# Spreading twelve product pieces over the turns of a recurrence, and writing the output operand behind them

## What was changed

The i product's eight pieces stand in turns 4, 6, 8, 10 (first 256 columns, the values of heads 0 and 1) and 19, 21, 23, 25 (the values of heads 2 and 3), the u product's four in turns 11, 13, 15, 17. The weights are streamed in that order. Pooling of group g moves from turn 18 + 2g to turn 14 + 2g. The output of a head waits only for its own half of i. Since i is now the last to read `h_hi` and `h_lo`, the pooled groups are first kept in `upad`, and the writes of heads 0, 1 and 2 and of the four groups into `h_hi` and `h_lo` stand in turns 27 to 35 (on VectorE one turn later).

```diff
@@ -308,8 +308,10 @@
         for l in range(2):
             W["keys", l] = stream(dram["w_mem_kv"][l], n_cols=D)
             W["values", l] = stream(dram["w_mem_kv"][l], n0=D, n_cols=D)
-        for n in "fgqiu":
-            W["E", n] = stream(dram["w_in_ab"], n0="uqfig".index(n) * 512, n_cols=512)
+        W["E", "i"] = []
+        for n, first, n_cols in (("f", 0, 512), ("g", 0, 512), ("q", 0, 512), ("i", 0, 256), ("u", 0, 512), ("i", 256, 256)):
+            ids = stream(dram["w_in_ab"], n0="uqfig".index(n) * 512 + first, n_cols=n_cols)
+            W["E", n] = W["E", "i"] + ids if n == "i" else ids
         W["E", "o"] = stream(dram["w_out_ab"])
 
         def attention_weights(l):
@@ -840,22 +842,22 @@
         N_LV = len(REC_LEVELS) + 1
         REC_ITEMS = [(hd, lv) for hd in range(REC_HEADS) for lv in range(N_LV)]
 
+
         N_TURNS = len(REC_ITEMS) + 4
-        I_FROM, U_FROM = 4, 12
+        I_TURNS, U_TURNS = (4, 6, 8, 10, 19, 21, 23, 25), (11, 13, 15, 17)
+        PIECE_TURNS = sorted(I_TURNS + U_TURNS)
+
+        UNIT_PIECE = (3, 3, 4, 5, 6, 7, 11, 11)
+        HEAD_FINALS, POOL_FINALS = {27: 0, 28: 1, 35: 2}, {29: 0, 30: 1, 31: 2, 32: 3}
 
         def pool_at(n, delay):
 
-            g = (n - 18 - delay) // 2
+            g = (n - 14 - delay) // 2
             return [g] if (n - delay) % 2 == 0 and 0 <= g < 4 else []
 
         def rec_units(n):
 
-            if n < I_FROM:
-                return 2 * W["E", "i"][0] + AHEAD - 1
-            if n < U_FROM:
-                return 2 * W["E", "i"][(n - I_FROM) // TT] + AHEAD - ((n - I_FROM) % TT == 0)
-            return 2 * W["E", "u"][0] + min(n - U_FROM, 4) + AHEAD
-
+            return 2 * W["E", "i"][0] + 3 - (n < 5) + sum(PIECE_TURNS[j] < n for j in UNIT_PIECE)
 
         def pe_even():
             ready = h_ready(EM)
@@ -871,13 +873,14 @@
                 if lv == 0:
                     turns = pe_rec_keys(hd)
                     outputs = pe_rec_output(hd - 1) if hd else iter(())
-                next(i_product if n < U_FROM else u_product, None)
+                if n in PIECE_TURNS:
+                    next(i_product if n in I_TURNS else u_product)
                 for g in pool_at(n, 1):
                     bank, empty = banks.take("pooled", g)
                     pe.wait_ge(empty, at("pool_mean", g), at("pool_w_landed"))
                     pe.do.matmul(bank, pool_w[:, g * P:(g + 1) * P], dve_tmp.tile("pool_mean", g), start=True, stop=True
                                  ).then_inc(*pe.sig("pooled", g))
-                    banks.give(("pooled", g), ("mixed_low", EM, g))
+                    banks.give(("pooled", g), ("pooled_kept", g))
                 bank, empty = banks.take("pairs", hd, lv)
                 left, right = (e_k[:, hd, :], e_q[:, hd, :]) if lv == 0 else [factor.tile("factor", hd, lv)] * 2
                 pe.wait_ge(empty)
@@ -922,7 +925,7 @@
         def pe_rec_output(hd):
             j = hd % 2
             o, empty = banks.take("rec_out", hd)
-            pe.wait_ge(empty, at("pairs_kept", hd, N_LV - 1), at("rec_v", 1, 3))
+            pe.wait_ge(empty, at("pairs_kept", hd, N_LV - 1), at("rec_v", hd // 2, 3))
             for tk in range(TT):
                 cur = slice(tk * P, (tk + 1) * P)
                 vh = e_v[:, tk, hd * P:(hd + 1) * P]
@@ -973,16 +976,22 @@
                         act.wait_ge(act.last)
                         act.do.activation(s, s, ACT.Exp, scale=-1.0).then_inc(*act.sig("decay_exp", hd, lv))
                 act_split(rec_units(n))
-                if I_FROM <= n < U_FROM:
-                    i, tk = (n - I_FROM) // TT, (n - I_FROM) % TT
+                if n in I_TURNS:
+                    i, tk = I_TURNS.index(n) // TT, I_TURNS.index(n) % TT
                     act.wait_ge(at("product", (EM, "i"), i, tk), at("token_root_kept", EM))
                     act.do.activation(e_v[:, tk, i * 256:(i + 1) * 256],
                                       banks.tile("product", (EM, "i"), i, tk)[:, 0:256], ACT.Identity,
                                       scale=token_root[:, tk:tk + 1]).then_inc(*act.sig("rec_v", i, tk))
                 for g in pool_at(n, 2):
-                    act.wait_ge(at("pooled", g), at("product", (EM, "u"), 3))
-                    act.do.activation(h_hi[:, g, :], banks.tile("pooled", g), ACT.Identity, scale=col("pool_scale", g)
-                                      ).then_inc(*act.sig("mixed_high", EM, g))
+                    act.wait_ge(at("pooled", g))
+                    act.do.activation(upad[:, g, POOL_PAD:], banks.tile("pooled", g), ACT.Identity,
+                                      scale=col("pool_scale", g)).then_inc(*act.sig("pooled_kept", g))
+                if n in HEAD_FINALS:
+                    act_rec_final(HEAD_FINALS[n])
+                if n in POOL_FINALS:
+                    g = POOL_FINALS[n]
+                    act.wait_ge(at("pooled_kept", g), at("product", (EM, "i"), 1, 3))
+                    act.do.copy(h_hi[:, g, :], upad[:, g, POOL_PAD:]).then_inc(*act.sig("mixed_high", EM, g))
                 if n >= 4:
                     hd, lv = REC_ITEMS[n - 4]
                     if lv == 0:
@@ -994,6 +1003,7 @@
                         run(outputs)
                         run(keys)
             run(act_rec_output(REC_HEADS - 1))
+            act_rec_final(REC_HEADS - 1)
             act_close(EM, W["E", "o"])
 
         def act_decay():
@@ -1041,9 +1051,10 @@
             act_tmp.give(("square", ("rec", hd), 0), ("summed", ("rec", hd), 0))
             act_warm()
             act_root(("rec", hd), 0, NORM_EPS, rec_root)
-            yield
-            act.wait_ge(at("rec_gated", hd), at("product", (EM, "u"), 3))
-            act.do.copy(h_hi[:, 4 + hd, :], s).then_inc(*act.sig("mixed_high", EM, 4 + hd))
+
+        def act_rec_final(hd):
+            act.wait_ge(at("rec_gated", hd), at("product", (EM, "i"), 1, 3))
+            act.do.copy(h_hi[:, 4 + hd, :], e_q[:, hd, :]).then_inc(*act.sig("mixed_high", EM, 4 + hd))
 
         def dve_even():
             dve.wait_ge(kv_home(1))
@@ -1114,16 +1125,20 @@
                     if lv == N_LV - 1:
                         run(outputs)
                         run(keys)
-                if 0 <= n - U_FROM < 4:
-                    dve_scaled((EM, "u"), [n - U_FROM], lambda c: upad[:, c, POOL_PAD:])
+                if n in U_TURNS:
+                    dve_scaled((EM, "u"), [U_TURNS.index(n)], lambda c: upad[:, c, POOL_PAD:])
                 for g in pool_at(n, 0):
                     dve_pooling(g)
-                for g in pool_at(n, 2):
+                if n - 1 in HEAD_FINALS:
+                    dve_rec_final(HEAD_FINALS[n - 1])
+                if n - 1 in POOL_FINALS:
+                    g = POOL_FINALS[n - 1]
                     dve.wait_ge(at("mixed_high", EM, g))
-                    dve.do.scalar_tensor_tensor(out=h_lo[:, g, :], in0=banks.tile("pooled", g),
-                                                scalar=col("pool_scale", g), in1=h_hi[:, g, :].bitcast(F32),
-                                                op0=ALU.mult, op1=ALU.subtract).then_inc(*dve.sig("mixed_low", EM, g))
+                    dve.do.tensor_tensor(h_lo[:, g, :], upad[:, g, POOL_PAD:], h_hi[:, g, :].bitcast(F32), ALU.subtract
+                                         ).then_inc(*dve.sig("mixed_low", EM, g))
+            dve_rec_final(2)
             run(dve_rec_output(REC_HEADS - 1))
+            dve_rec_final(REC_HEADS - 1)
             dve_close(EM)
 
         def dve_decay(c):
@@ -1211,8 +1226,10 @@
                                         op1=ALU.mult).then_inc(*dve.sig("rec_scaled", hd))
             dve.wait_ge(dve.last)
             dve.do.tensor_tensor(s, s, e_gate[:, hd, :], ALU.mult).then_inc(*dve.sig("rec_gated", hd))
+
+        def dve_rec_final(hd):
             dve.wait_ge(at("mixed_high", EM, 4 + hd))
-            dve.do.tensor_tensor(h_lo[:, 4 + hd, :], s, h_hi[:, 4 + hd, :].bitcast(F32), ALU.subtract
+            dve.do.tensor_tensor(h_lo[:, 4 + hd, :], e_q[:, hd, :], h_hi[:, 4 + hd, :].bitcast(F32), ALU.subtract
                                  ).then_inc(*dve.sig("mixed_low", EM, 4 + hd))
 
         def pool_even():
```

More of the change, by code:

```diff
@@ L111 @@
                      "rec_gated rec_key rec_qd rec_scaled rec_state rec_tail rec_tail_diff clipped gated",
-    "act_even_done": "bounded gate_abs gate_exp bound_exp decay_exp gate_sigmoid key_sigmoid lb_exp rec_kT rec_lead rec_tail_exp rec_v soft",
+    "act_even_done": "pooled_kept bounded gate_abs gate_exp bound_exp decay_exp gate_sigmoid key_sigmoid lb_exp rec_kT rec_lead rec_tail_exp rec_v soft",
     "dve_rw_done": "one_minus a_turned_kept ahat bhat conv_centered conv_in conv_normed conv_pad conv_scaled conv_silu conv_tap "
```

## What the kernel has to compute

```python
def even_mixer(h, w_in, pool_w, pool_scale, lb, out_gain, w_out):
    z = h @ w_in
    u, q, fz, i, g = jnp.split(z, cuts, axis=-1)          # 512 columns each
    pooled = causal_multiscale_pool(u.reshape(B_, S_, POOL_GROUPS, POOL_GROUP_DIM))
    a_out = jnp.einsum('bsgc,gcd->bsgd', pooled, pool_w).reshape(B_, S_, POOL_WIDTH) * pool_scale
    fz32 = jnp.clip(fz.astype(jnp.float32), -GATE_CLIP, GATE_CLIP)
    logf = jax.nn.log_sigmoid(fz32) + jnp.log1p(lb * jnp.exp(-fz32))
    k = (1.0 - lb) * jax.nn.sigmoid(-fz32)
    o = hgrn2_chunkwise(hs(q), hs(k), hs(i), hs(logf))    # 4 heads of 128; i holds the values
    o = rmsnorm(o, out_gain) * jax.nn.silu(hs(g))
    return jnp.concatenate([a_out, o.reshape(B_, S_, REC_WIDTH)], axis=-1) @ w_out
```

## Where the time went without the edit

| what | value |
|---|---|
| median of 3 runs | 4066.32 us |
| the profiled execution's own time, its span | 4060.72 us, 4059.4 us |
| TensorE, VectorE, ScalarE, GpSimd busy in the span | 90%, 52%, 35%, 37% |
| chain of waits that ended last, by engine | TensorE 74%, VectorE 16%, ScalarE 4% |
| mean granted TensorE clock | 0.949 |
| turns 4 to 35 on TensorE and VectorE | from about 226 us, last masked copy starts at 368.4 us |
| pairs groups of two turns with an i piece, on the chain | start at 251.90 us and 255.66 us |
| VectorE is about to write the last pooled group (L1123, on the chain) | 346.25 us |
| pairs masked copy (L1171), one | 0.73 us |
| one matmul of a piece: i (256 columns), u (512 columns), mean as recorded | 0.28 to 0.29 us, 0.40 to 0.41 us |

### Its profile

One profiled execution on the slowest core, in us unless ns is written; L12 is line 12 of the kernel. 1 busy time (PEld: TensorE's weight loads), 2 busy tenths in 40 slices (PEclk: granted clock), 3 DMA queues, 4 the chain that ended last, 5 costly groups with the idle time before them and its releaser, 6 DMA issues.

```text
span 4059.4 us, 50035 instructions
## 1 busy us (share of the span) xinstructions
PE 3650.7 (90%) x19310; PEld 2966.7 (73%) x19310; DVE 2122.4 (52%) x4445; ACT 1421.4 (35%) x2076; POOL 1485.3 (37%) x724
## 2 busy tenths in 40 slices
PE   4986889999999899979885798789999999999998
PEld 4875667887767578857773487668878888888885
DVE  2265446555445374245767329999973332323334
ACT  3544433334334332234323332234433323322232
POOL 5742224444223234333210143222234454454452
PEclk8998999999999999989876899899999999999999
DMA  4520114443212134222000123335563544445441
GB/s 158 176 76 32 63 52 156 135 146 104 71 55 94 51 117 133 93 73 81 27 2 21 52 94 117 96 117 184 205 213 128 166 145 145 156 137 164 140 157 56
DMA packets 298042, 445.39 MB, mean 110 GB/s; under 512 B 8144, under 2 KB 219088, under 8 KB 295760
## 3 DMA queue, kind: packets, MB, share of 16 engines
q1 hardware_dynamic: 278640, 371.22, 28.0%
q0 software_dynamic: 19168, 70.98, 5.4%
HBM read 383.45 MB, written 58.72 MB: 109 GB/s over the span
## 4 chain that ended last, share of the span: by engine, by line
PE 74%; DVE 16%; ACT 4%; issue 3%; POOL 1%; DMA 1%; DVEq 0%; POOLq 0%; ACTq 0%; SPq 0%
PE bank L438 21%; PE bank L440 20%; PE bank L439 20%; PE bank L2576 3%; PE bank L519 2%; DVE arena_rw L2110 2%; POOL split_low L424 1%; DVE arena L2657 1%; PE bank L1629 1%; PE bank L1653 1%; DVE arena L2659 1%; DVE arena L2663 1%; PE bank L1287 1%; PE bank L1914 1%; DVE arena L2661 1%
## 5 line engine op out<-in xcount | busy, mean ns | idle before, releaser
L424 POOL TENSOR_TENSOR split_low<-weights,split_high 128x1024 fp32r<-128x1024 f32 x554 | 1343.7, 2432 | 2219.1 <-ACT split_high L416 2211.0
L438 PE MATMUL bank<-normed_high,split_high 128*128 128x512 f32 x2480 | 990.2, 399 | 76.1 <-issue 38.8
L439 PE MATMUL bank<-normed_low,split_high 128*128 128x512 f32 x2480 | 974.6, 393 | 0.0
L440 PE MATMUL bank<-normed_high,split_low 128*128 128x512 f32 x2480 | 974.1, 393 | 0.0
L416 ACT CAST split_high<-weights 128x1024 fp32r<-128x1024 f32 x554 | 574.4, 1047 | 677.1 <-PE bank L440 577.0
L438 PEld LDWEIGHTS bank<-normed_high,split_high 128*128 128x128 f32 x2480 | 472.1, 190 | 185.8 <-issue 52.8
L438 PE MATMUL bank<-hidden_high,split_high 128*128 128x512 f32 x1536 | 600.9, 391 | 7.2 <-ACT hidden_high L2652 4.8
L440 PE MATMUL bank<-hidden_high,split_low 128*128 128x512 f32 x1536 | 599.1, 390 | 0.0
L439 PE MATMUL bank<-hidden_low,split_high 128*128 128x512 f32 x1536 | 599.0, 390 | 0.0
L439 PEld LDWEIGHTS bank<-normed_low,split_high 128*128 128x128 f32 x2480 | 472.6, 191 | 99.1 <-issue 3.1
L440 PEld LDWEIGHTS bank<-normed_high,split_low 128*128 128x128 f32 x2480 | 471.2, 190 | 100.8
(11 more groups left out here) (385 smaller groups left out, 4254.8 us busy)
## 6 DMA issues: line engine op xcount, KB each, us to landing
weights<-in_w_ff SPq DMA_DIRECT2D x64, 1024.0 KB, 5.4
weights<-in_peer_u SPq DMA_DIRECT2D x64, 1024.0 KB, 5.9
weights<-in_peer_v SPq DMA_DIRECT2D x64, 1024.0 KB, 5.0
gate_table<-arena SPq DMA_DIRECT2D x16, 2048.0 KB, 7.7
gates<-gate_table POOLq DMA_DIRECT2D x32, 1024.0 KB, 9.8
weights<-in_cond_w SPq DMA_DIRECT2D x24, 1024.0 KB, 5.3
early_table<-branch SPq DMA_DIRECT2D x72, 256.0 KB, 2.1
lates<-early_table POOLq DMA_DIRECT2D x18, 1024.0 KB, 11.2
```

Source lines behind the costliest of these rows:

```text
L424: pool.do.tensor_tensor(lo, raw_unit(u), hi.bitcast(F32), ALU.subtract).then_inc(*pool.sig("split_low", u))
L438: pe.do.matmul(o, ah, bh, start=first, stop=False)
L439: pe.do.matmul(o, ah, bl, start=False, stop=False)
L440: return pe.do.matmul(o, al, bh, start=False, stop=last)
```

## Forecast, written ahead of the run

Bounds: TensorE in turns 4 to 15, a TensorE-VectorE loop to 25, VectorE to 35. Terms gave 119 us against 142.5, 23 us less; minus 3 us for clock, 20 us reach the end: 4046 us, 8 in 10 between 4034 and 4059.

## On the chip

Change in run time: -0.34%.

The kernel after takes 4051.47 us (median of 7 runs, 4048.89 to 4054.56) where the kernel before took 4065.56 us in the same comparison (7 runs): a ratio of 0.9966, 95% interval 0.9954 to 0.9977, or 14 us less. The forecast was 4046 us. The profiled execution took 4048.89 us, its span is 4047.6 us, and the mean granted clock is 0.951.

What follows compares the result with a forecast made beforehand.

Steps and rivals of the forecast that it cites:

- The first turns: Turns 4 to 10 of the first layer's recurrence take 19 us, turns 11 to 14 with two u pieces 16 us.
- The pooling loop: Turns 15 to 21: about 43 us; the 12 us loop for two turns stays, only its low-clock part shrinks.
- Turns 22 to 25: These turns of the first layer's recurrence were forecast to take 11 us.
- the last ten, 25 us with the operand writes: Turns 26 to 35, VectorE-bound at 2.3 us a turn before, take 25 us including the operand writes moved there.
- the forecast's terms for the stretch: Terms for turns 4 to 35, with 5 us of lead-in: 119 us against 142.5 before, 23 us less.
- The clock: In turns 4 to 35, 3 us taken off the 23 us saving for pieces at a lower clock.
- the strongest way to the other side: Clock 0.57 to 0.8 throughout, about 40 us more for pieces, exponentials held back: about 4080 us; slower had 0.05.
- The operand writes: Writes that now stand in the last ten turns, counted within their 25 us.

## Review

### Why the prediction was right, and which term was too small

The forecast was 4046 us, 20 us less; measured are 4051.47 us, 14 us less, inside the range of 4034 to 4059 us. The main cause is the one it named: twelve pieces of the i and u products that had stood packed in turns 4 to 15, with VectorE idle, now run while VectorE works. With the pieces packed again, pooling back in its old turns and every other part of the change kept, the kernel took 4061.72 us, 1.0001 of the time before (0.9990 to 1.0011). With the pieces spread and only the pooling put back it took 4055.56 us, 0.9976 (0.9966 to 0.9985), against 0.9966 for the whole change. Between these two kernels only the places of the pieces differ.

Point by point:

- The first turns. It was said that turns 4 to 14 would end 40 us after 226 us. The masked copy of turn 14 starts at 267.29 us, 41.3 us after. Right within 1.3 us.
- The pooling loop. It was said that the loop between a pool mean on VectorE and its matmul on TensorE stays, with pieces of the products below it, 43 us for turns 15 to 21. It took 45.8 us. The loop stayed for two of the four groups only. The pooled matmuls of the first two stand behind u pieces, wait for no pool mean and take 1.10 and 1.12 us at a granted clock of 1.00. Those of the last two wait 7.0 and 5.4 us and take 2.08 us each, at a granted clock of 0.50 and 0.55, as all four did before (1.96 to 2.07 us). The i piece before the third is done long before the pool mean: TensorE still stood still for 7.0 us behind it. In all its wait for pool means went from 23.5 to 12.4 us.
- Turns 22 to 25: 11 us forecast, 11.5 us measured.
- **The term that was mis-sized** is "the last ten, 25 us with the operand writes". They took 31.2 us, 6.2 of the 10.8 us by which the forecast's terms for the stretch (119 us in all) fell short of the 129.8 us measured. First, the base was wrong: their length before had been read as 2.3 us a turn from one window in which VectorE was 9.75 us of 10 busy. From turn 25's masked copy at 339.64 us to turn 35's at 368.43 us it was 28.8 us, 2.9 us a turn, and VectorE was busy for 22.4 of 28.9 us there; the chosen window was a denser part. Second, the change itself brought two of GpSimd's low parts of the output's weights into these turns: one VectorE subtraction took 2.24 us instead of 0.68 and one product 2.57 instead of 0.42. With GpSimd's low parts of the i, u and first output weights cut to an eighth, the last ten turns took 28.8 us, 2.4 us less.
- Lengthened VectorE operations had no term in the sum at all. With the low parts cut, turns 5 to 35 took 112.6 us instead of 119.3 and the kernel after took 4044.38 us; 2.4 us of this lie in the last ten turns, 4.3 us in the twenty before them. The same cut in the kernel before took 1.2 us off the stretch and changed nothing in the time (ratio 1.0004, 0.9994 to 1.0013). So about 7 us of what the spreading wins are given back in this way, half the size of the gain.
- The clock. 3 us were taken off the saving for pieces at a lower clock, and the strongest way to the other side was a clock of 0.57 to 0.8 throughout, with ScalarE held back by its waits for pieces. The granted clock was 0.97 between 226 and 290 us (1.00 before) and 0.87 between 290 and 330 us (0.70 before); in the last window, 330 to 370 us, it was 0.79 against 0.83. TensorE was busier than before in both later windows (26.8 us instead of 20.8, 28.4 instead of 21.2), yet the clock was higher in one and lower in the other, so what the spread does to the clock in general is not shown, nor is the term of 3 us separated by any run. ScalarE waited 0.2 us for pieces between 226 and 356 us.
- The operand writes were counted as work that only moves. With the pieces packed and the writes behind them the kernel took the same time within 0.1%, so no cost of moving them is seen.

The median is inside the range although the sum of the terms was 10.8 us too short: the reserve of 3 us for the clock took up a part of it, and the range was wide enough for the rest.

What is not separated: cutting GpSimd's low parts ends the stretching of VectorE's operations, and it also frees GpSimd earlier for its half of the factor products. TensorE waits 2.2 us in all for those products in the kernel after and 2.2 us with the low parts cut, and in neither does it wait for a low part, so the saving does not come by that way on TensorE. Which of the lengthened operations is worth how much was not measured one by one.

### What to carry to other kernels

When matmul work is moved into a stretch that another engine bounds, look at what follows it by dependence: buffers come free later, and the preparation for the next stage (here two low parts on GpSimd, 5.24 us together) can land in a stretch where another engine's work is on the chain. To size a stretch, count from one landmark to the next over all its turns; don't multiply a pitch read from its busiest window. And before moving pieces, ask which engine idles at the old place and which at the new one: here the gain was in the pieces that changed from alone to overlapped, not in the order of what is written behind them.

### What the runs showed of the hardware that was not expected

The length of a small VectorE operation can be set by GpSimd alone: 2.38 us for a product of 16 columns, thirteen times its usual 0.18 us, beside a low part of 2.39 us; with the low part cut to 0.46 us the same product took 0.45 us. It goes the other way too. In the kernel after, GpSimd's product of 256 columns that began at 342.57 us took 2.53 us (0.73 us elsewhere), and VectorE ran these in a row meanwhile (GpSimd's line first):

```profile
342.57 2.53 POOL L1249 TENSOR_TENSOR branch<-arena,branch 128x256 f32<-128x256 f32 x1 [3.76 <-ACT branch L977]
```

```profile
342.29 0.68 DVE L1202 TENSOR_TENSOR tmp<-arena,tmp 128x512 f32<-128x512 f32 x1
342.89 0.68 DVE L1232 TENSOR_TENSOR normed_low<-arena,normed_high 128x512 fp32r<-128x512 f32 x1
343.49 0.68 DVE L1104 TENSOR_TENSOR branch<-arena 128x512 f32<-128x512 f32 x1
344.10 0.41 DVE L1113 TENSOR_TENSOR branch<-arena,branch 128x256 f32<-128x256 f32 x1
344.43 0.72 DVE L1186 COPY_PREDICATED arena<-arena,bank 128x512 f32<-128x512 uint32 x1
```

GpSimd's operation does not get in between four of them, and ends 0.67 us after the masked copy, which reads PSUM, has begun. The page "SBUF — State Buffer" of the Trainium skill, section "SBUF: two separate sides", states that the lock on the shared ports is held for the whole instruction. In this trace GpSimd was kept out over four in a row, each of which followed the last without a gap. That the four held the ports one after the other is read from the times alone. With the low parts cut, GpSimd's product at the same place took 2.54 us.
